# Down projection of a squared-ReLU MLP by one level of Strassen's scheme (Winograd's form, seven products), with the weight sums split over GpSimd and VectorE

## The chip, the cores and the metric

One Trainium2 chip, all 8 of its cores. Each core computes 2048 of the 16384 tokens (half of one sequence of 4096, with a halo of 128 tokens); the cores do not talk to each other. The metric is the device time of the slowest core in microseconds. One core has TensorE (PE), VectorE (DVE), ScalarE (ACT), GpSimd (POOL) and SyncE (SP), and DMA queues that SP and POOL feed. The kernel is written with one instruction stream for each engine and semaphores between them.

## What is computed

One decoder layer: attention with a sliding window beside a gated spatial MLP, then a channel MLP, each followed by a LayerNorm. The change touches only the last line's `@ w_down` and the LayerNorm behind it.

```python
D_MODEL = 1024; D_FF = 4096
def squared_relu_mlp(x, w_up, w_down):
    return jnp.square(jax.nn.relu(x @ w_up)) @ w_down
...
x = layer_norm(DEEPNORM_ALPHA * x + mixed, ln1_g[l], ln1_b[l])
x = layer_norm(DEEPNORM_ALPHA * x + squared_relu_mlp(x, w_up[l], w_down[l]), ln2_g[l], ln2_b[l])
```

## The kernel before

**Tiling.** A core works in two groups of 1024 tokens (`NG` = 2), a group being `NB` = 8 blocks of 128 tokens, or two halves `th` of 512 tokens. A group runs through stages: zv, zu, kv, q, attention with the gate and branch projections, the output projection with the first LayerNorm (`o_A` to `o_C`), and `mlp(0)` and `mlp(1)`, the two halves `fh` of the 4096 hidden features.

**mlp(fh).** First 32 up units (`up_unit`, L1161): one multiplies a 1024 x 128 slice of `w_up` with 512 tokens of `x1T` in 8 matmuls of 512 columns (helper `mm8`, L457) into one PSUM bank; ACT squares the bank into scratch, and DVE multiplies by (bank > 0) and writes bf16 into `hreg`, which is `reg3` for hidden features 0 to 7 (of 128) and `reg4` for 8 to 15. For fh = 0 the units run th outermost, and 12 of the 32 are already done among the output projection; for fh = 1 they run fi outermost. Then the down stage: for each block `d_A` (L1260) runs `dmm` (L1230) four times, 32 matmuls in all at L1237, into two PSUM banks: lhsT is a 128 x 128 piece of `hreg`, rhs 512 columns of a `w_down` tile. For fh = 0 one DVE operation over 1024 columns adds the banks to ALPHA times `x1` (f32, `reg1`). For fh = 1 one DVE operation (L1295) adds them to `x1` and sums the row, ACT squares (L1301), POOL raises to the power -0.5 (L1305), and `d_C` (L1309) applies scale and shift in two DVE operations over 1024 columns and stores the block from SP. Three blocks of the last group (`spread`) do the second of these as an ACT copy and two POOL additions. The very last block is cut into column pieces by `dcol` (L1244), and its pieces are evicted and measured one by one.

**Ring.** All weights go through `NSLOT` = 6 slots of 128 x 4096 bf16 (1 MB in SBUF), in the fixed order of `stream`. `ring_pump` (L473) issues the next load on POOL's queue as soon as a slot is released in the program; each load waits for the last reader of its slot. The up tiles of fh are followed by its four `w_down` tiles, each holding 512 hidden features x 1024 columns.

**Order.** Nothing is ordered by hand beyond the program order. `Prog.op` records each operation with its reads and writes; `schedule` (L95) is a planner that then orders every engine's stream by estimated costs, choosing at each step among the first 16 (PE), 8 (ACT), 12 (DVE), 6 (POOL) or 3 (SP) operations the one that can start first. It plans with the cost written at each operation (`timed`, `.cost`) and with fixed delays between engines; it knows nothing of ports that engines share. The order within an engine is fixed at build time. `alias_after` makes a new buffer in old memory wait for the old one's readers. PSUM has 8 banks of 128 x 512 f32, handed out in rotation by `bank`.

## Time and profile before

| | before |
|---|---|
| median of 3 runs | 1014.93 us (1014.80 to 1014.99) |
| span of the profiled execution, slowest core (6) | 1013.3 us |
| spans of the other cores | 1011.9 to 1012.8 us |
| busy PE / DVE / ACT / POOL | 993.8 / 589.0 / 355.2 / 102.6 us |
| granted TensorE clock, mean of the core | 0.995 |

The page is one profiled execution on the slowest core; its span runs from the first to the last instruction, 1.6 us less than the median time. Busy times are sums over the instructions of an engine. Matmuls overlap, so the mean length of one (379 ns) is not its share of PE's time. L457 is a helper, so its rows hold many stages; L1237 is the down projection alone. "idle before" is the time in which the engine stood still ahead of the instructions of a row, with the instruction that ended it.

### The profile page before, as it was taken

The page shows a single profiled execution, that of the slowest core. Times are in us where ns is not written, and L with a number is a line of the kernel's source. Part 1 is how long each engine was busy: PE and PEld are TensorE (multiplying, and loading weights), DVE is VectorE, ACT ScalarE, POOL GpSimd, SP SyncE. Part 2 cuts the span into 40 slices and gives each one's busy share as a digit, 9 for nine tenths or more (in the row PEclk, how much of TensorE's full clock was granted, in tenths as well). Part 3 has the DMA queues.
Part 4 walks back from the last instruction along what each step waited for, and adds up shares of the span by engine and source line. Part 5 has one row for each costly group of instructions (what it writes and reads, how often), then busy time and mean ns, then how long its engine had stood idle before and what let it go on. Part 6 is the DMA issues. An engine that isn't in the chain of part 4 may idle for free.

```text
span 1013.3 us, 16971 instructions; the slowest of 8 cores (1011.9 to 1013.3 us)
## 1 busy us (share of the span) xinstructions
PE 993.8 (98%) x5800; PEld 494.6 (49%) x5910; DVE 589.0 (58%) x1252; ACT 355.2 (35%) x557; POOL 102.6 (10%) x161
## 2 busy tenths in 40 slices
PE   8999999999999999999999999999999999999996
PEld 3446555544444444444444645555444444444443
DVE  4877688746785312434576738886496832134354
ACT  0447656621333200331124655665133430023222
POOL 4120000000110000001123000000010000010013
PEclk9999999999999999999999999999999999999998
DMA  9996243253787803953298422544276564087022
GB/s 158 180 187 117 34 77 60 43 146 83 137 142 154 150 2 47 161 83 84 83 168 152 69 42 43 95 74 83 69 150 117 90 125 77 1 127 123 1 83 84
DMA packets 20630, 98.85 MB, mean 98 GB/s; under 512 B 2369, under 2 KB 3265, under 8 KB 12098
## 3 DMA queue, kind: packets, MB, share of 16 engines
q0 software_dynamic: 13200, 73.14, 45.0%
q1 hardware_dynamic: 7346, 24.61, 7.2%
q8 instruction: 49, 0.80, 0.3%
q14 instruction: 35, 0.29, 0.1%
HBM read 162.50 MB, written 8.39 MB: 169 GB/s over the span
## 4 chain that ended last, share of the span: by engine, by line
PE 97%; issue 1%; DVE 1%; ACT 0%; DVEq 0%; ACTq 0%
PE ps L457 64%; PE ps L1237 21%; PE ps L723 3%; PE ps L1008 2%; PE ps L860 1%; PE ps L966 1%; PE ps L567 1%; PE ps L788 1%; PE ps L1060 1%; PE ps L1154 1%; PE ps L1250 1%; PE ps L1030 1%; PE ps L1029 1%; ACT reg L435 0%; DVE scr L438 0%
## 5 line engine op out<-in xcount | busy, mean ns | idle before, releaser
L457 PE MATMUL ps<-reg,ring 128*128 128x512 bf16 x1494 | 340.7, 379 | 3.1 <-DVE den L415 0.9
L457 PE MATMUL ps<-xT_s,ring 128*128 128x512 bf16 (+1 forms) x1066 | 245.4, 377 | 3.0 <-issue 1.6
L457 PEld LDWEIGHTS ps<-reg,ring 128*128 128x128 bf16 x1536 | 147.4, 98 | 172.5 <-issue 1.6
L1237 PE MATMUL ps<-ring,reg 128*128 128x512 bf16 x973 | 213.8, 379 | 1.0
L429 ACT ACTIVATE scr<-ps 128x512 f32<-128x512 f32 x128 | 76.4, 597 | 259.6 <-PE ps L457 253.1
L457 PEld LDWEIGHTS ps<-xT_s,ring 128*128 128x128 bf16 x1104 | 103.0, 98 | 114.8 <-issue 3.3
L1237 PEld LDWEIGHTS ps<-ring,reg 128*128 128x128 bf16 x992 | 97.1, 98 | 117.0
L418 DVE SCALAR_TENSOR_TENSOR reg<-ps,scr 128x512 bf16<-128x512 f32 x128 | 88.4, 690 | 111.1 <-ACT scr L429 110.9
L978 DVE CUSTOM_DVE_ANT_1 scr<-ps,lnbuf 128x384 f32<-128x384 f32 x128 | 68.2, 549 | 27.7 <-PE ps L966 26.1
L429 ACT ACTIVATE scr<-scr,amx 128x384 bf16<-128x384 f32 x128 | 71.2, 606 | 27.6 <-DVE amx L418 22.0
L429 ACT ACTIVATE scr<-ps,hgate 128x512 f32<-128x512 f32 x64 | 43.7, 683 | 82.5 <-PE ps L457 81.9
L418 DVE SCALAR_TENSOR_TENSOR reg<-reg,ps 128x1024 f32<-128x1024 f32 x16 | 19.5, 1221 | 90.4 <-PE ps L1237 90.4
L485 POOL DMA_DIRECT2D ring<-wst x62 | 34.2, 553 | 354.3 <-PE ps L457 165.0
L418 DVE SCALAR_TENSOR_TENSOR scr<-scr,lst,lnbuf 128x1024 f32<-128x1024 f32 (+1 forms) x47 | 57.7, 1234 | 6.9 <-POOL lst L1305 6.2
L457 PE MATMUL ps<-ring,reg 128*128 128x512 bf16 x252 | 57.7, 379 | 0.2
L655 POOL TENSOR_TENSOR lst<-lst,mhalf 128x1 f32<-128x1 f32 x33 | 24.9, 753 | 223.7 <-DVE lst L423 140.3
L1301 ACT ACTIVATE scr<-scr,lst 128x1024 f32<-128x1024 f32 x15 | 17.2, 1148 | 84.8 <-DVE lst L423 84.8
L418 DVE SCALAR_TENSOR_TENSOR scr<-scr,ps 128x512 f32<-128x512 f32 x32 | 22.0, 687 | 39.5 <-PE ps L457 39.2
L415 DVE TENSOR_TENSOR reg<-scr,reg 128x512 bf16<-128x512 f32 x64 | 42.8, 686 | 2.6
L457 PEld LDWEIGHTS ps<-ring,reg 128*128 128x128 bf16 x256 | 25.1, 98 | 30.2
L1295 DVE CUSTOM_DVE_ANT_0 scr<-reg,ps 128x1024 f32<-128x1024 f32 x15 | 18.3, 1221 | 27.0 <-PE ps L1237 27.0
L1008 PEld LDWEIGHTS ps<-identb,scr 128*128 128x128 bf16 x384 | 26.4, 98 | 14.0 <-issue 0.3
(107 smaller groups left out, 849.6 us busy)
## 6 DMA issues: line engine op xcount, KB each, us to landing
ring<-wst POOLq DMA_DIRECT2D x62, 1024.0 KB, 11.2
regK<-x SPq DMA_DIRECT2D x16, 512.0 KB, 6.4
...
lnbuf<-lnrep SPq DMA_DIRECT2D x4, 1024.0 KB, 10.2
xT_s<-xt POOLq DMA_DIRECT2D x2, 1024.0 KB, 21.9
ring<-wz POOLq DMA_DIRECT2D x2, 1024.0 KB, 10.6
...
```

What stands on the lines that cost most here:

```text
L415: return timed(P.op(eng, lambda e: e.tensor_tensor(out=out, in0=in0, in1=in1, op=op), reads=R, writes=W), dve_cost(out))
L418: return timed(P.op("dve", lambda e: e.scalar_tensor_tensor(out=out, in0=in0, scalar=scalar, in1=in1, op0=op0, op1=op1), reads=R, writes=W ...
L429: return timed(P.op("act", lambda e: e.activation(out=out, in_=in_, func=func, bias=bias, scale=scale), reads=R, writes=W), act_cost(out), ...
L457: r = e.matmul(out, lhsT=a, rhs=b, start=(k == 0), stop=(k == 7))
L485: timed(P.op("pool", (lambda dst, src: lambda e: e.dma_start(out=dst, in_=src))(dst, src), writes=[new], dma=True, chan=ring_chan[s]), 6.7)
L655: ahead(timed(P.op("pool", lambda e: e.tensor_tensor(out=t[:, 15:16], in0=t[:, 14:15], in1=mhalf[:, 0:1], op=ALU.pow), reads=[b, pv, C["mh ...
L723: r = e.matmul(ps[:, 4 * half + b4, :], lhsT=xp[th][:, k, b4 * 128:b4 * 128 + 128], rhs=wz[half][:, k, :], start=(k % 4 == 0), stop=(k % 4 ...
L978: o = P.op("dve", (lambda sub: lambda e: e.tensor_tensor_reduce(out=mv[:, sub], in0=ps[:, sb0:sb0 + 2, sub * 192:(sub + 1) * 192], in1=mk[ ...
L1008: r = e.transpose(out=PTp[:, (p_ * 3 + i) * 128:(p_ * 3 + i + 1) * 128], in_=c["p16"][:, p_, i * 128:(i + 1) * 128], identity=identb[:])
L1237: r = e.matmul(ps[:, b2 + half, :], lhsT=hreg[fi // 8][:, th, fi % 8, bb * 128:(bb + 1) * 128], rhs=wd[quarter][:, fi % 4, half * 512:(hal ...
L1295: P.op("dve", lambda e: e.tensor_tensor_reduce(out=r2, in0=xb_, in1=flat2(b2), scale=1.0, scalar=0.0, op0=ALU.add, op1=ALU.add, accum_out= ...
L1301: timed(P.op("act", lambda e: e.activation(out=sqs, in_=r2, func=AF.Square, bias=t[:, 1:2], scale=1.0, accum_out=t[:, 2:3]), reads=br2 + [ ...
```

## The change

Per pair of blocks i = p (tokens of th = 0) and j = p + 4 (th = 1) the product [A11 A12; A21 A22] x [B11 B12; B21 B22] is computed with seven block products. A11 is the activation of block i for hidden features 0 to 7 of the half (128 x 1024), A12 the same for 8 to 15, A21 and A22 those of block j. B11 and B12 are the left and right 512 columns of `w_down` for features 0 to 7, B21 and B22 for 8 to 15; the host packs the four `w_down` tiles of a half in that way, in the order (0,0), (0,1), (1,1), (1,0).

- Sums of activations, DVE, bf16, 128 x 1024, four a pair: S1 = A21 + A22 (into scratch), S3 = A11 - A21, S2 = S1 - A11, S4 = A12 - S2, the last three in place in `hreg`.
- Sums of weights, once per half and group, each in two instructions of 128 x 2048 bf16: T1 = B12 - B11 and T2 = B22 - T1 on DVE, T3 = B22 - B12 and T4 = B21 - T2 on POOL. For fh = 0 all but the second part of T4 are put among the last up units (`plan`, numbered by unit); for fh = 1 T1 and T3 are, while T2 and T4 lie in the memory of `x1T`, which up units read, and come in the first pair (`late`).
- Products, each 8 matmuls into one bank: A11 B11, A12 B21, (here the seventh product of the previous pair, A22 T4, if there is one), S1 T1, S2 T2, S4 B22, S3 T3. Three banks hold them; S2 T2, S3 T3 and A22 T4 accumulate on A11 B11 in bank B, S4 B22 on S1 T1 in bank E.
- Evictions, DVE, 512 columns, seven a pair instead of two of 1024: each adds a bank to its half of `x1`; in fh = 1 the last one of each half block also writes the row sum.
- In fh = 1 every block but the last now uses the ACT copy and two POOL additions in `d_C`, with a separate scratch buffer.
- In the last down stage of the core only pairs 0 to 2 are done so; blocks 3 and 7 are computed plainly.

The core of the diff:

```diff
+                def sums(out, in0, in1, op, R, W_, k0, eng="dve"):
+                    ks = slice(k0, k0 + 4)
+                    timed(P.op(eng, lambda e: e.tensor_tensor(out=out[:, ks], in0=in0[:, ks], in1=in1[:, ks], op=op), reads=R, writes=W_), 1.15 if eng == "dve" else 4.5)
...
+                    sums(T[which], in0, in1, ALU.subtract, R, B_T[which][part], part * 4, "pool" if which in (3, 4) else "dve")
+
+                plan = {19: (1, 0), 21: (1, 1), 27: (3, 0), 28: (3, 1), 29: (2, 0), 30: (2, 1), 31: (4, 0)} if fh == 0 else \
+                       {16: (1, 0), 18: (1, 1), 21: (3, 0), 23: (3, 1)}
+                u0 = 32 - len(ups)
+                for iu, (fi, th) in enumerate(ups, u0):
                     up_unit(fh, fi, th)
+                    if iu in plan:
...
+                late = [(4, 1)] if fh == 0 else [(2, 0), (2, 1), (4, 0), (4, 1)]
...
+                def prod(bk, A, R, wt, start):
                     def f(e):
                         r = None
-                        for fi in range(quarter * 4, quarter * 4 + 4):
-                            for half in halves:
-                                r = e.matmul(ps[:, b2 + half, :], lhsT=hreg[fi // 8][:, th, fi % 8, bb * 128:(bb + 1) * 128],
-                                             rhs=wd[quarter][:, fi % 4, half * 512:(half + 1) * 512], start=(fi == 0), stop=(fi == 15))
+                        for k in range(8):
+                            r = e.matmul(ps[:, bk, :], lhsT=A[:, k], rhs=wt[:, k], start=(start and k == 0), stop=(k == 7), skip_group_check=not start)
                         return r
-                    o = P.op("pe", f, reads=dsl[quarter][1] + [B_hT[fh][fi][th] for fi in range(quarter * 4, quarter * 4 + 4)],
-                             writes=[B_ps[b2 + h] for h in halves])
-                    o.cost = 0.864 * len(halves)
+                    timed(P.op("pe", f, reads=R, writes=[B_ps[bk]]), 8 * 0.216)
...
+                def asum(out, in0, in1, op, R, W_):
+                    timed(P.op("dve", lambda e: e.tensor_tensor(out=out, in0=in0, in1=in1, op=op), reads=R, writes=W_), 0.62)
...
+                def addto(blk, l, bk, final):
+                    xv, bx = x1[:, blk, l * 512:(l + 1) * 512], B_xh[blk][l]
+                    if fh == 0 and (blk, l) not in started:
+                        started.add((blk, l))
+                        stt(xv, xv, ALPHA, ps[:, bk, :], ALU.mult, ALU.add, [bx, B_ps[bk]], [bx])
+                    elif fh == 0 or not final:
+                        tt(xv, xv, ps[:, bk, :], ALU.add, [bx, B_ps[bk]], [bx])
+                    else:
+                        if rr[blk] is None:
+                            s = rot("st", NST)
+                            r2, br2 = h2(2 * rot("r2", 3))
...
+                def pair(p, before):
+                    i, j = p, p + 4
+                    a11, a12, a21, a22 = [quarter(th, h, p) for th in range(2) for h in range(2)]
+                    b11, b12, b21, b22 = [B_Q[fh][th][h][p] for th in range(2) for h in range(2)]
+                    bB, bD, bE = bank(), bank(), bank()
+                    asum(s1, a21, a22, ALU.add, hbufs(1, 0) + hbufs(1, 1) + [b21, b22], bs1)
+                    prod(bB, a11, hbufs(0, 0) + [b11] + weights(0, 0)[1], weights(0, 0)[0], True)
+                    asum(a21, a11, a21, ALU.subtract, hbufs(0, 0) + hbufs(1, 0) + [b11], [b21])
+                    prod(bD, a12, hbufs(0, 1) + [b12] + weights(1, 0)[1], weights(1, 0)[0], True)
+                    if before is not None:
+                        before()
+                    addto(i, 0, bB, False)
+                    asum(a11, s1, a11, ALU.subtract, bs1, [b11])
+                    while late and late[0][0] == 2:
+                        sum_T(*late.pop(0))
+                    addto(i, 0, bD, True)
+                    asum(a12, a12, a11, ALU.subtract, hbufs(0, 1) + [b11], [b12])
+                    while late:
+                        sum_T(*late.pop(0))
+                    prod(bE, s1, bs1 + bT(1), T[1], True)
+                    addto(j, 1, bE, False)
+                    prod(bB, a11, [b11] + bT(2), T[2], False)
+                    addto(i, 1, bB, False)
+                    prod(bE, a12, [b12] + weights(1, 1)[1], weights(1, 1)[0], False)
+                    addto(i, 1, bE, True)
+                    prod(bB, a21, [b21] + bT(3), T[3], False)
+                    addto(j, 1, bB, True)
+                    if fh == 1:
+                        moments(i)
+                        d_C(i)
+
+                    def finish():
+                        prod(bB, a22, hbufs(1, 1) + [b22] + bT(4), T[4], False)
+                        addto(j, 0, bB, True)
+                        if fh == 1:
+                            moments(j)
+                            d_C(j)
+                    return finish
...
+                        hh, bhh = h2(10)
+                        ahead(stt(hh, r2, t[:, 1:2], lnbuf[:, 0, :], ALU.add, ALU.mult, br2 + [B_st[s], B_ln], bhh), 0.2)
+                        act(r2, hh, AF.Copy, bhh + [B_st[s], B_rs[s]], br2, scale=t[:, 15:16])
+                        for half in range(2):
+                            hs = slice(half * 512, (half + 1) * 512)
+                            tt(r2[:, hs], r2[:, hs], lnbuf[:, 1, hs], ALU.add, [br2[half], B_ln], [br2[half]], eng="pool").cost = 1.2
...
+                before = None
+                for p in range(3 if last else 4):
+                    before = pair(p, before)
+                before()
+                if last:
+                    plain(3)
+                    plain(7)
                 else:
-                    for blk in range(NB):
-                        d_A(blk)
-                        d_C(blk)
+                    wd[0, 1][1].extend(bT(3))
...
-        slots += [tile(w_dn0[(fh * 4 + i) * 512:(fh * 4 + i + 1) * 512], 0, 1024) for i in range(4)]
+        slots += [tile(w_dn0[fh * 2048 + j * 1024:fh * 2048 + j * 1024 + 1024], l * 512, 512) for j, l in ((0, 0), (0, 1), (1, 1), (1, 0))]
```

## Rows read from the trace of the kernel before

**Rows 1.** The page: busy us of each engine, and the granted clock in 40 slices.

```profile
PE 993.8 (98%) x5800; PEld 494.6 (49%) x5910; DVE 589.0 (58%) x1252; ACT 355.2 (35%) x557; POOL 102.6 (10%) x161
...
PEclk9999999999999999999999999999999999999998
```

**Rows 2.** The page: chain that ended last, by engine, then by line.

```profile
PE 97%; issue 1%; DVE 1%; ACT 0%; DVEq 0%; ACTq 0%
PE ps L457 64%; PE ps L1237 21%; PE ps L723 3%; PE ps L1008 2%; PE ps L860 1%; PE ps L966 1%; PE ps L567 1%; PE ps L788 1%; PE ps L1060 1%; PE ps L1154 1%; PE ps L1250 1%; PE ps L1030 1%; PE ps L1029 1%; ACT reg L435 0%; DVE scr L438 0%
```

**Rows 3.** Busy us (count) by stage: down, up, down, zv, down, tail.

```profile
core 6: us, PE busy (x) PEld busy (x) DVE busy (x) ACT busy (x) POOL busy (x), PEclk, DMA share, GB/s
344.40:399.80 55.40, 55.14 (x253) 25.15 (x257) 9.32 (x9) 0.60 (x1) 2.11 (x4) 1.00 0.20 35
399.80:455.10 55.30, 55.04 (x253) 25.05 (x256) 22.66 (x32) 18.52 (x31) 2.34 (x4) 1.00 0.81 127
455.10:510.40 55.30, 55.04 (x253) 25.05 (x256) 28.84 (x43) 9.29 (x15) 12.24 (x11) 1.00 0.30 84
510.40:565.00 54.60, 54.34 (x267) 25.44 (x271) 38.64 (x65) 20.38 (x25) 12.40 (x16) 1.00 0.89 154
...
948.90:1004.30 55.40, 55.08 (x284) 26.72 (x286) 28.05 (x47) 12.73 (x18) 13.85 (x13) 1.00 0.14 58
1004.30:1013.30 9.00, 0.00 (x0) 0.00 (x0) 3.77 (x8) 0.00 (x0) 1.47 (x2) 0.64 0.30 117
```

**Rows 4.** Groups by line: busy us, mean ns of one | idle before.

```profile
L1237 PE MATMUL ps<-ring,reg 128*128 128x512 bf16 x973 | 213.8, 379 | 1.0
L1237 PEld LDWEIGHTS ps<-ring,reg 128*128 128x128 bf16 x992 | 97.1, 98 | 117.0
L418 DVE SCALAR_TENSOR_TENSOR scr<-scr,ps 128x512 f32<-128x512 f32 x32 | 22.0, 687 | 39.5 <-PE ps L457 39.2
```

**Rows 5.** The same view, shapes apart: bf16 and f32 on DVE.

```profile
L418 DVE SCALAR_TENSOR_TENSOR reg<-reg,ps 128x1024 f32<-128x1024 f32 x16 | 19.5, 1221 | 90.4 <-PE ps L1237 90.4
L438 DVE COPY scr<-ps 128x768 bf16<-128x768 bf16 x46 | 25.5, 553 | 12.9 <-PE ps L1008 12.8
L438 DVE COPY reg<-ps 128x1024 bf16<-128x1024 bf16 x12 | 8.2, 686 | 3.0 <-PE ps L1154 3.0
L444 DVE COPY regK<-ps 128x1024 f32<-128x1024 f32 x1 | 1.2, 1225 | 3.6 <-PE ps L576 3.6
L415 DVE TENSOR_TENSOR wsTb<-reg 128x1024 bf16<-128x1024 f32 x1 | 1.2, 1216 | 0.0
```

**Rows 6.** The same view: additions on POOL.

```profile
L415 POOL TENSOR_TENSOR scr<-scr,lnbuf 128x512 f32<-128x512 f32 x6 | 7.5, 1268 | 4.4 <-ACT scr L429 4.4
L994 POOL TENSOR_TENSOR bes<-negsink,amx 128x16 f32<-128x16 f32 x16 | 3.3, 209 | 171.7 <-DVE amx L418 85.1 <-DVE den L1043 68.5 <-ACT scr L429 18.2
```

**Rows 7.** Timeline of a second-half down stage: start us, us, what [idle before].

```profile
465.10 0.15 DVE L424 TENSOR_SCALAR lst<-lst 128x1 f32<-128x1 f32 x1 [1.44 <-ACT scr L1301]
465.22 1.28 DVE L418 SCALAR_TENSOR_TENSOR scr<-scr,lst,lnbuf 128x1024 f32<-128x1024 f32 x1
465.47 1.46 POOL L1305 TENSOR_TENSOR lst<-lst,mhalf 128x1 f32<-128x1 f32 x1 [8.69 <-DVE lst L424]
467.05 1.28 DVE L418 SCALAR_TENSOR_TENSOR scr<-scr,lst,lnbuf 128x1024 f32<-128x1024 f32 x1 [0.54 <-POOL lst L1305]
...
472.14 1.28 DVE L418 SCALAR_TENSOR_TENSOR scr<-scr,lst,lnbuf 128x1024 f32<-128x1024 f32 x1
472.43 1.39 POOL L1305 TENSOR_TENSOR lst<-lst,mhalf 128x1 f32<-128x1 f32 x1 [5.50 <-DVE lst L424]
```

**Rows 8.** Timeline: a POOL copy beside two DVE sums, then one alone.

```profile
86.92 1.28 DVE L415 TENSOR_TENSOR reg<-scr,reg 128x512 bf16<-128x512 f32 x2
...
87.46 1.21 POOL L871 COPY xT_s<-regK 128x512 bf16<-128x512 bf16 x1 [14.00 <-PE ps L788]
...
542.65 0.61 POOL L844 COPY regK<-xT_s 128x512 bf16<-128x512 bf16 x1
```

**Rows 9.** Timeline: from the last up unit into the first down stage.

```profile
344.44 15.92 PE L1237 MATMUL ps<-ring,reg 128*128 128x512 bf16 x72
344.81 0.60 ACT L429 ACTIVATE scr<-ps 128x512 f32<-128x512 f32 x1 [1.13 <-PE ps L457]
...
351.62 1.22 DVE L418 SCALAR_TENSOR_TENSOR reg<-reg,ps 128x1024 f32<-128x1024 f32 x1 [5.35 <-PE ps L1237]
```

**Rows 10.** Timeline of POOL: issues of ring loads.

```profile
324.50 0.57 POOL L485 DMA_DIRECT2D ring<-wst  x1 [19.11 <-PE ps L457]
331.40 0.53 POOL L485 DMA_DIRECT2D ring<-wst  x1 [6.34 <-PE ps L457]
338.31 0.53 POOL L485 DMA_DIRECT2D ring<-wst  x1 [6.37 <-PE ps L457]
345.21 0.53 POOL L485 DMA_DIRECT2D ring<-wst  x1 [6.38 <-PE ps L457]
...
441.92 0.76 POOL L485 DMA_DIRECT2D ring<-wz  x1 [13.30 <-PE ps L457]
456.03 0.75 POOL L485 DMA_DIRECT2D ring<-wz  x1 [13.35 <-PE ps L457]
```

**Rows 11.** The page: DMA issues, KB each, median us to landing.

```profile
ring<-wst POOLq DMA_DIRECT2D x62, 1024.0 KB, 11.2
```

**Rows 12.** Timeline near the end: POOL additions beside DVE.

```profile
993.78 0.55 POOL L1305 TENSOR_TENSOR lst<-lst,mhalf 128x1 f32<-128x1 f32 x1 [2.29 <-DVE lst L424]
...
995.77 2.50 POOL L415 TENSOR_TENSOR scr<-scr,lnbuf 128x512 f32<-128x512 f32 x2 [1.44 <-ACT scr L429]
...
997.40 1.22 DVE L1295 CUSTOM_DVE_ANT_0 scr<-reg,ps 128x1024 f32<-128x1024 f32 x1 [3.82 <-PE ps L1237]
```

More of the change, by code:

```diff
@@ L1219, in mlp, with weights @@
                         for th in range(2):
-                            Prog.alias_after([B_hT[1][fi][th]], [B_hT[0][fi][th]])
+                            Prog.alias_after([B_hT[1][fi][th]], [B_hT[0][fi][th]] + B_Q[0][th][fi // 8])
                     load_ln(1)
-                for fi, th in ups:
+                last = g == NG - 1 and fh == 1
+                wd = {}
+                def weights(j, l):
+                    if (j, l) not in wd:
+                        s, b_ = acquire((g, "dn", fh * 4 + {(0, 0): 0, (0, 1): 1, (1, 1): 2, (1, 0): 3}[j, l]))
+                        wd[j, l] = (s[:, :].rearrange("p (k n) -> p k n", k=8), b_)
+                    return wd[j, l]
@@ L1227, in mlp @@
-                wd = [s[:, :].rearrange("p (f n) -> p f n", f=4) for s, _ in dsl]
+                late = [(4, 1)] if fh == 0 else [(2, 0), (2, 1), (4, 0), (4, 1)]
                 dc = [dict() for _ in range(NB)]
-                def dmm(blk, b2, quarter, halves):
-                    th, bb = blk // 4, blk % 4
+                rr = [None] * NB
+                if fh == 0:
+                    s1, bs1 = h1(8)
+                else:
+                    s1, bs1 = h1(6)
+                s1 = s1.bitcast(BF16).rearrange("p (k t) -> p k t", k=8)
@@ new lines, in moments @@
+                def moments(blk, both=True):
+                    r2, br2, s, bsum = rr[blk]
+                    t, bst = lst[:, s, :], B_st[s]
+                    if both:
+                        ahead(ts(t[:, 1:2], t[:, 0:1], t[:, 3:4], ALU.add, bsum, [bst], -1.0 / D, ALU.mult))
+                    else:
+                        ahead(ts(t[:, 1:2], t[:, 0:1], -1.0 / D, ALU.mult, bsum, [bst]))
+                    bsq, = parts(1, [bst])
+                    sq_, bsq_ = h1(7 + rot("sqs", 2))
+                    timed(P.op("act", lambda e: e.activation(out=sq_.bitcast(BF16), in_=r2, func=AF.Square, bias=t[:, 1:2], scale=1.0, accum_out=t[:, 2:3]),
+                               reads=br2 + [bst], writes=bsq_ + [bsq]), 1.16)
+                    pv, B_rs[s] = parts(2, [bst])
+                    ahead(ts(t[:, 14:15], t[:, 2:3], 1.0 / D, ALU.mult, [bst, bsq], [pv], EPS, ALU.add))
+                    ahead(timed(P.op("pool", lambda e: e.tensor_tensor(out=t[:, 15:16], in0=t[:, 14:15], in1=mhalf[:, 0:1], op=ALU.pow),
+                                     reads=[bst, pv, C["mhalf"]], writes=[B_rs[s]]), 0.75), 1.0)
+                    dc[blk] = (r2, br2, s)
@@ L1250, in f @@
                             r = e.matmul(ps[:, bk, 0:n], lhsT=hreg[fi // 8][:, th, fi % 8, bb * 128:(bb + 1) * 128],
-                                         rhs=wd[fi // 4][:, fi % 4, c0:c0 + n], start=(fi == 0), stop=(fi == 15))
+                                         rhs=wd[fi // 8, l][0][:, fi % 8, o:o + n], start=(fi == 0), stop=(fi == 15))
                         return r
-                    timed(P.op("pe", f, reads=[b_ for _, bs_ in dsl for b_ in bs_] + [B_hT[fh][fi][th] for fi in range(16)], writes=[B_ps[bk]]),
-                          16 * 0.216 * n / 512)
@@ new lines, in plain @@
+                def plain(blk):
+                    b2 = bank2()
+                    th, bb = blk // 4, blk % 4
+                    s = rot("st", NST)
+                    t = lst[:, s, :]
+                    r2, br2 = h2(2 * rot("r2", 3))
+                    if blk < NB - 1:
+                        dcol(blk, b2, 0, 512)
+                        dcol(blk, b2 + 1, 512, 512)
+                        bsum = parts(1, [B_st[s]])
+                        P.op("dve", lambda e: e.tensor_tensor_reduce(out=r2, in0=x1[:, blk, :], in1=flat2(b2), scale=1.0, scalar=0.0, op0=ALU.add, op1=ALU.add,
+                                                                     accum_out=t[:, 0:1]),
+                             reads=B_xh[blk] + [B_ps[b2], B_ps[b2 + 1]], writes=br2 + bsum).cost = 1.16
+                        rr[blk] = (r2, br2, s, bsum)
+                        moments(blk, False)
+                    else:
+                        xb_ = x1[:, blk, :]
@@ L1345, in group @@
             mlp(1, [])
[L1346 to L1347 removed]
+            return {"vx": B_vl + B_vh, "bzv": B_bzn, "x1": B_xh, "x1T": B_x1T + B_T2 + B_T4, "tk": B_T1,
+                    "h": [[[B_hT[1][fi][th] for fi in range(h * 8, h * 8 + 8)] + B_Q[1][th][h] for th in range(2)] for h in range(2)]}
         carry = None
```

117 lines of the change are left out of this document (63 added, 54 removed).

## Prediction

> **What bounds the kernel now.** I read four views in this order. The busy shares and the slices [rows 1]: PE is busy 98% of the span at nearly full granted clock, DVE 58%, POOL 10%. The chain that ended last [rows 2]: 97% of it is PE work, 21% at line 1237, the down projection; no other engine holds more than 1%. So time is won only where PE gets less to do, and lost only where PE is made to wait. The table by stages [rows 3]: there are four down stages (two groups, two halves fh), about 55.3 us each, PE busy in all but 0.3 us of each; DVE is busy 9.3 us of 55.4 in the first-half stage and 28.8 in the second-half one, so it has room, but unequally. Last the costs of single operations [rows 4 to 6] and three places where POOL and DVE meet [rows 7, 8].
> The last matmul ends near 1004.3 us and 9 us of tail follow it (last row of rows 3). The span is 1013.3 and the median of the runs 1014.93, so 1.6 us lie around the span; I work on the span and add them.
>
> **What goes.** A down stage has 256 matmuls of 512 columns and lasts 55.3 us: 0.216 us each [rows 3]. Per pair of 128-token blocks (p and p + 4) before has 64, the change 7 products of 8, so 56, 12.1 us instead of 13.8. Three stages have four pairs, the last has three and does blocks 3 and 7 as before: 15 pairs x 8 x 0.216 = 25.9 us less PE work. Loading of weights (98 ns a matmul, beside PE) hides as now. The tail stays: block 7 is cut in the same pieces and DVE has two plain blocks, 13.8 us, to clear what it owes. Term: -25.9.
>
> **What DVE gets.** Before, a pair costs DVE two evictions of 1024 columns, 2 x 1.22 us. After, seven of 512 columns at 0.69 us (the shape of the third row of rows 4), 4.8, and four sums of 1024 bf16. No row shows a sum with bf16 on both sides in SBUF. Nearest: a bf16 copy of 1024 takes 0.69 against 1.22 in f32, and a f32 sum of 1024 takes 1.22 [rows 5]; I take 0.69, since width of type is what separates those rows, and keep 1.22 as the upper end. A pair then holds DVE for 4.8 + 2.8 = 7.6 us of 12.1 in a first-half stage (upper end 9.7): it fits. In a second-half stage LayerNorm is added; the change replaces its second 1.28 us operation by an ACT copy and two POOL adds, leaving 1.28 + 2 x 0.15 a block [rows 7] and four accumulator reads of 0.08: 7.6 + 3.5 = 11.1 us of 12.1 (upper end 13.2, more than PE's 12.1). So DVE has 8% to spare in these stages. ACT gets two 1.15 us operations and a 0.19 read a block, 5 us a pair: hidden. SP's 512 KB stores are the same ones. The stores of y wait for POOL's adds, nothing on PE waits for them.
> The weight sums T1 and T2 are 4 instructions of 2048 bf16 on DVE, 1.22 each by the slope of the rows 5 copies (0.55 at 768, 0.69 at 1024), 2.4 at the f32 rate. T1, and in the first half T2, fall under the up stage, where DVE is busy 0.41 of the time [rows 3] and a late eviction has eight PSUM banks, some 12 us, of cover: nothing.
>
> **Handoffs inside a pair.** Two products per pair write a bank whose eviction must be through one product after it was filled: product 5 (bank E, after one on bank B) and product 6 (bank B). One product is 8 x 0.216 = 1.73 us; PE to DVE takes 0.27 (the first block's 32 matmuls from 344.44 end at 351.35, DVE starts at 351.62 [rows 9]), the eviction 0.69, DVE back to another engine about 0.2 [rows 7]. 0.57 us are left, less than any operation that DVE may have begun. 30 such places. Below: 0 (the planner orders around them); above: 30 x 0.69, if DVE always has one ahead. I take 0.1 us each, 3 us, since DVE is 60% busy in one half and 90% in the other, but the planner knows these costs.
> **Start of a second-half down stage.** There T2 can only start when x1T has been read, at the end of up. Before the fourth product, due 5.2 us later, DVE has an eviction, T2 (2.4), three quarter sums and two evictions: 0.69 + 2.4 + 2.1 + 1.4 = 6.6 us, 1.4 too many. Twice; between 0 (PE takes a later product first) and 3.4; I take 2.
>
> **What POOL gets.** T3 and T4, four instructions of 2048 bf16 a stage. Its only large sums in the trace take 1.27 us for 512 f32; 16 elements take 0.21 [rows 6]. By that slope 4.4 us, by proportion 5.1. POOL also issues the ring's loads, so up to 9 us of sums may stand before one. It is early enough: the fh = 1 up weights that are issued at 338 and 345 are used only in the stage that begins at 399.8, and the next group's, issued at 442 and 456, from 510.4 [rows 3, 10]: nothing. T3 needs the third down slot, issued 324.5 and landed about 11 us later (the median landing time [rows 10, 11]), thus about 336: T3 runs till 345, and T4 behind it till about 354. In the second-half stages T3 is done well inside up, and T4 follows T2, from about 2 us after the start for 9 us. T4 is wanted 13.8 us after a stage's start (after eight products): its own time is hidden. What it does to DVE is not.
> **POOL against DVE.** The row to read is the power of one element, 0.55 us when DVE is idle [rows 12], 1.46 and 1.39 when it begins 0.25 us into a DVE operation with two SBUF inputs: it ends 0.43 us after that operation does [rows 7]. And a POOL copy of 512 takes 1.21 beside two such DVE sums, 0.61 without [rows 8]. So POOL is held for the rest of a DVE operation with two SBUF inputs. The mirror case, DVE beginning one while POOL works, is not in the trace: POOL's big adds meet only DVE operations that read PSUM or one SBUF tensor, and these keep their 1.22 us [rows 12]. All quarter sums have two SBUF inputs, and so has LayerNorm's operation.
> The Trainium skill speaks against this change here: SBUF — State Buffer, "Who interferes with whom", says that the pair of ports is taken for a whole instruction by whichever of the two begins first and that the other fully waits. The trace agrees in the one direction it shows; by the rule a quarter sum would stand behind a whole 4.4 us piece.
> My price, from rows alone: per stage the two pieces of T4 cover the first 9 to 11 us of the first pair, when products 3, 4 and 5 each want a fresh quarter sum. Lower end 0, if DVE passes. Upper end: two pieces less PE's slack of about one sum each, 2 x 3.5 = 7 us a stage, 28 in all. I take 2.2 us a stage, 8.8, because sums that come together pass together as the two DVE sums of rows 8 did, and because some begin before the piece. The LayerNorm adds (two of 1.27 a block, 14 blocks) can each hold a DVE operation at most 1.27: 0 to 8 in all (DVE's own slack covers the rest), I take 2.
> **Sum.** -25.9 + 3 + 2 + 8.8 + 2 = -10.1. Span 1003.2, time 1004.8; I say 1005.
>
> **Rivals.**
> 1. DVE is not held by POOL. Then only 3 + 2 are charged: -20.9, 994 us (990.5 with no charge at all, 999 with twice the charge). For it: every DVE row keeps its length to 1%. Against: the port is plainly shared [rows 7, 8].
> 2. POOL's pieces hold DVE whole: 28 + 2 + 3 + 4 - 25.9 = +11, 1026 us, slower. The one mechanism is the first pair of each stage, PE idle at products 3 to 5 behind a quarter sum that waits for T4. It turns the sign once a piece costs PE more than (25.9 - 7) / 8 = 2.4 us. Its span: 1017 to 1026.
> 3. DVE becomes the bound because bf16 sums run at the f32 rate: 13.2 - 12.1 = 1.1 us x 7 pairs = 7.7, and 2.4 more at the starts: 1015, no change. Against: the copies [rows 5].
> 4. The change does less than it says (slots land late, the planner orders PE so that it waits anyway, DVE's debt spills into the next group's zv stage where it is 71% busy [rows 3]): 3 to 6 us on the forecast, 1008 to 1011.
>
> **How the numbers follow.** Forecast (1000 to 1010) 0.43; rival 1 0.25; rival 2 0.16; rival 3 0.08; rival 4 0.08. Faster by over 0.2% (below 1012.9) takes the forecast, rivals 1 and 4 and a little of 3: 0.77. Slower (above 1017): 0.18. Within: 0.05. 0.2% is about what a measurement of this kernel tells from no change. The range leaves out the best fifth of rival 1 and most of rival 2: 992 to 1017.
>
> **What would show it.** PE busy should fall from 993.8 by about 25.9 whatever happens; if not, the product count is wrong. Idle before PE products in the down stages, released by DVE quarter sums, should be 2 us a stage and sit in the first pair; if it is 7, rival 2; if near 0, rival 1. The bf16 sums should last 0.69 us (1.22: rival 3) and POOL's pieces 4.4. DVE busy in a second-half down stage should be near 45 us of a stage of 51. The forecast is wrong if PE waits in every pair alike, which would mean the handoffs or DVE's load and not POOL, or if waits turn up in up stages, which would mean late slots.

## The result and the profile after

| | before | after |
|---|---|---|
| median of 4 runs | 1014.87 us (1014.78 to 1014.99) | 1024.97 us (1024.30 to 1026.12) |
| ratio, 95% interval | | 1.0101 (1.0085 to 1.0116) |
| span of the profiled execution | 1013.3 us | 1022.8 us |
| matmul weight loads recorded | 5910 | 5790 |
| time of DVE / POOL in work | 589.0 / 102.6 us | 705.4 / 195.8 us |

The change makes the kernel 10 us slower. The forecast was 1005 with a range of 992 to 1017; what came is rival 2, which was put at 1026. Executions in which the cores of one die show a lower granted clock and a longer time are left out of every median here (1 of 10 in `e4`, 5 of 6 in `e5`, 1 of 4 in `e9` and in `e11`). The page of after, its busy times, its clock and the top of its chain, against [rows 1, 2]:

```profile
PE 983.7 (96%) x5790; PEld 484.0 (47%) x5790; DVE 705.4 (69%) x1405; ACT 368.6 (36%) x569; POOL 195.8 (19%) x201
...
PEclk9999999999999899999999999999999998999997
...
PE 93%; DVE 4%; issue 1%; ACT 0%; POOL 0%; POOLq 0%; DVEq 0%; ACTq 0%
```

120 weight loads are gone, the 15 x 8 matmuls that were to go. But the chain now holds 4% of DVE, and the clock has two slices at 8. The table of PE's waits says where (line waited at, engine and tile waited for; us in total, times, longest):

```profile
PE ps L1307 <- DVE scr L1312: 19.5, 4, 6.9
...
PE ps L1307 <- DVE reg L1312: 1.6, 2, 0.8
```

L1307 is a product, L1312 a quarter sum (one of S1 to S4). Nearly all of the wait is four waits for `scr`, which is S1 of the first pair, once in each down stage. The timeline of the first one (start us, us, what, idle before):

```profile
344.37 3.62 PE L1307 MATMUL ps<-ring,reg 128*128 128x512 bf16 x16
344.79 0.57 POOL L485 DMA_DIRECT2D ring<-wst  x1
345.38 4.07 POOL L1245 TENSOR_TENSOR scr<-ring,scr 128x2048 bf16<-128x2048 bf16 x1
346.20 8.40 DVE L1312 TENSOR_TENSOR scr<-reg 128x1024 bf16<-128x1024 bf16 x1
349.39 0.57 POOL L485 DMA_DIRECT2D ring<-wst  x1
349.98 4.06 POOL L1245 TENSOR_TENSOR scr<-ring,scr 128x2048 bf16<-128x2048 bf16 x1
354.84 3.48 PE L1307 MATMUL ps<-regK,scr 128*128 128x512 bf16 x8 [6.86 <-DVE scr L1312]
...
358.16 1.89 PE L1307 MATMUL ps<-scr,reg 128*128 128x512 bf16 x8
```

L1245 are the two pieces of T4. S1, 0.68 us of work elsewhere, begins 0.8 us into the first piece and ends 0.56 us after the end of the second (354.04). The product S1 T1 waits 6.86 us for it. In a second-half stage each piece holds one sum, and on this core PE waits 3.08 and 0.79:

```profile
458.42 4.05 POOL L1245 TENSOR_TENSOR reg<-ring,reg 128x2048 bf16<-128x2048 bf16 x1 [0.31 <-DVE reg L1245]
459.32 3.69 DVE L1312 TENSOR_TENSOR scr<-reg 128x1024 bf16<-128x1024 bf16 x1
...
463.27 2.98 PE L1307 MATMUL ps<-regK,scr 128*128 128x512 bf16 x8 [3.08 <-DVE scr L1312]
...
464.30 4.37 POOL L1245 TENSOR_TENSOR reg<-ring,reg 128x2048 bf16<-128x2048 bf16 x1 [1.83 <-DVE reg L1245]
465.29 3.93 DVE L1312 TENSOR_TENSOR reg<-scr,reg 128x1024 bf16<-128x1024 bf16 x1
...
469.36 1.89 PE L1307 MATMUL ps<-reg 128*128 128x512 bf16 x8 [0.79 <-DVE reg L1312]
```

The 0.79 us understate the second hold. The two products between the waits ran partly at the lower clock (the first took 2.98 us). On core 6 of the same execution they ran at full clock, and PE waited longer behind them:

```profile
460.95 1.89 PE L1307 MATMUL ps<-regK,scr 128*128 128x512 bf16 x8 [3.07 <-DVE scr L1312]
...
467.05 1.89 PE L1307 MATMUL ps<-reg 128*128 128x512 bf16 x8 [2.48 <-DVE reg L1312]
```

From the first of these products to the third it is 6.10 us there and 6.09 on core 5. So the two holds cost 3.08 + 6.09 - 2 x 1.73 = 5.7 us of such a stage at either clock.

The same by stretches on core 5, with PE's busy time first (the columns of rows 3):

```profile
344.40:403.20 58.80, 51.94 (x234) 23.05 (x233) 37.38 (x46) 1.19 (x2) 11.74 (x9) 0.94 0.32 55
346.00:354.84 8.84, 1.99 (x10) 0.71 (x8) 8.74 (x3) 0.00 (x0) 8.01 (x3) 0.80 0.90 160
354.84:358.16 3.32, 3.32 (x9) 1.14 (x10) 2.84 (x5) 0.00 (x0) 0.00 (x0) 0.51 0.97 155
358.16:403.20 45.04, 45.04 (x210) 20.44 (x209) 25.11 (x38) 0.60 (x1) 2.15 (x4) 1.00 0.17 29
456.58:514.60 58.02, 54.01 (x241) 23.56 (x240) 53.79 (x83) 17.46 (x23) 30.49 (x23) 0.97 0.23 64
...
951.28:1008.00 56.72, 52.48 (x265) 24.70 (x263) 47.06 (x78) 16.11 (x21) 28.64 (x21) 0.97 0.12 47
1008.00:1022.80 14.80, 0.00 (x0) 0.00 (x0) 4.87 (x9) 1.15 (x1) 3.96 (x4) 0.57 0.27 107
```

Behind the first stall PE has no idle time for the rest of the stage (45.04 of 45.04). Right after the stall the granted clock is 0.51, the lower of the two levels (1.2 GHz), for 3.32 us. The next product begins only then, where the eight matmuls of this one take 8 x 0.216 = 1.73 us at 2.4 GHz: some 1.6 us more.

**Where the 35 us are.** An ideal of 1013.3 - 25.9 = 987.4 stands against a span of 1022.8. A stage of 224 matmuls should last 48.4 us. The first one lasts 58.8, less 1.7 for eight matmuls of the next stage that the planner moved into it: 8.7 too long (6.9 idle, 1.6 of slow clock). The third has nearly the same idle time (6.5). The second, 58.0 less 3.5 for 16 moved matmuls, is 6.1 too long (5.7 of it behind the two held sums). The last takes 56.7 us for the 265 recorded matmuls that take 50.9 in `e7` (experiment 5), so it is 5.8 too long. The tail behind the last matmul, which ends at 1008.0, grew from 9.0 [rows 3] to 14.8. Together, with the third stage put at 8.7 as well, 2 x 8.7 + 6.1 + 5.8 + 5.8 = 35.1.

### The profile page after: what moved, and what is told of

Read it like the earlier page. It is cut to its first block, busy times and chain, and to the rows that moved or that the text cites. A ratio compares the mean times of both kernels' runs of the same rounds, so it can differ in the third digit from the quotient of the medians.

```text
span 1022.8 us, 17271 instructions; the slowest of 8 cores (1018.4 to 1022.8 us)
## 1 busy us (share of the span) xinstructions
PE 983.7 (96%) x5790; PEld 484.0 (47%) x5790; DVE 705.4 (69%) x1405; ACT 368.6 (36%) x569; POOL 195.8 (19%) x201
## 4 chain that ended last, share of the span: by engine, by line
PE 93%; DVE 4%; issue 1%; ACT 0%; POOL 0%; POOLq 0%; DVEq 0%; ACTq 0%
PE ps L457 64%; PE ps L1307 16%; PE ps L723 3%; DVE scr L1312 2%; PE ps L1008 2%; PE ps L860 1%; PE ps L966 1%; PE ps L1358 1%; DVE reg L1312 1%; PE ps L1029 1%; PE ps L1030 1%; PE ps L567 1%; PE ps L788 1%; PE ps L1154 1%; PE ps L1060 1%
## 5 line engine op out<-in xcount | busy, mean ns | idle before, releaser
L457 PE MATMUL ps<-reg,ring 128*128 128x512 bf16 x1536 | 345.0, 379 | 0.0
L457 PE MATMUL ps<-xT_s,ring 128*128 128x512 bf16 x1104 | 250.7, 377 | 0.0
L457 PEld LDWEIGHTS ps<-reg,ring 128*128 128x128 bf16 x1536 | 147.5, 98 | 172.4 <-issue 1.6
L457 PEld LDWEIGHTS ps<-xT_s,ring 128*128 128x128 bf16 x1104 | 103.0, 98 | 114.8 <-issue 3.3
L1307 PE MATMUL ps<-ring,reg 128*128 128x512 bf16 x456 | 103.8, 383 | 0.0
L1307 PEld LDWEIGHTS ps<-ring,reg 128*128 128x128 bf16 x456 | 45.1, 99 | 55.6 <-issue 3.3
L457 PE MATMUL ps<-ring,reg 128*128 128x512 bf16 x256 | 57.9, 379 | 0.0
L1307 PE MATMUL ps<-regK,scr 128*128 128x512 bf16 x120 | 33.6, 430 | 19.5 <-DVE scr L1312 19.5
L418 DVE SCALAR_TENSOR_TENSOR scr<-scr,lst,lnbuf 128x1024 f32<-128x1024 f32 (+1 forms) x35 | 46.5, 1338 | 2.4 <-DVE lst L424 1.6
L415 DVE TENSOR_TENSOR reg<-scr,reg 128x512 bf16<-128x512 f32 x64 | 42.8, 686 | 3.0 <-DVE den L415 0.4
L415 POOL TENSOR_TENSOR scr<-scr,lnbuf 128x512 f32<-128x512 f32 x30 | 40.9, 1380 | 18.3 <-ACT scr L429 18.3
L415 DVE TENSOR_TENSOR reg<-reg,ps 128x512 f32<-128x512 f32 x45 | 30.4, 683 | 17.2 <-PE ps L1307 17.2
L457 PEld LDWEIGHTS ps<-ring,reg 128*128 128x128 bf16 x256 | 25.0, 98 | 30.2
L1343 ACT ACTIVATE scr<-scr,lst 128x1024 bf16<-128x1024 f32 x15 | 17.2, 1148 | 58.8 <-DVE lst L424 56.7
## 6 DMA issues: line engine op xcount, KB each, us to landing
ring<-wst POOLq DMA_DIRECT2D x62, 1024.0 KB, 10.8
```

What stands on the lines that cost most here:

```text
L415: return timed(P.op(eng, lambda e: e.tensor_tensor(out=out, in0=in0, in1=in1, op=op), reads=R, writes=W), dve_cost(out))
L418: return timed(P.op("dve", lambda e: e.scalar_tensor_tensor(out=out, in0=in0, scalar=scalar, in1=in1, op0=op0, op1=op1), reads=R, writes=W ...
L457: r = e.matmul(out, lhsT=a, rhs=b, start=(k == 0), stop=(k == 7))
L1307: r = e.matmul(ps[:, bk, :], lhsT=A[:, k], rhs=wt[:, k], start=(start and k == 0), stop=(k == 7), skip_group_check=not start)
L1343: timed(P.op("act", lambda e: e.activation(out=sq_.bitcast(BF16), in_=r2, func=AF.Square, bias=t[:, 1:2], scale=1.0, accum_out=t[:, 2:3]), ...
```

## The experiments

All are made from the changed kernel, and each ratio stands against runs of the kernel before on the same chip. The medians of before on the chips used lie within 0.2 us of each other, so times are subtracted from one another as well.

**1. All weight sums on DVE.**

```diff
-    sums(T[which], in0, in1, ALU.subtract, R, B_T[which][part], part * 4, "pool" if which in (3, 4) else "dve")
+    sums(T[which], in0, in1, ALU.subtract, R, B_T[which][part], part * 4, "dve")
```

> All four weight sums on DVE, nothing else changed. Port theory (a quarter sum on DVE, which reads two SBUF tensors, stands behind every POOL sum that reads SBUF until that one ends): the first-half down stages lose their 7 us of idle PE and the slow clock after it, the second-half ones most of theirs, no DVE sum of 1024 lasts over 0.8 us outside LayerNorm's POOL adds; 996 to 1003 us. DVE-load theory (DVE has too much work in the down stages, and POOL's sums only add waits of their own): DVE gets 4 x 4.9 us more of it, the stages stay as long as they are, 1020 us or more.

Measured: 1001.65 us (999.57 to 1002.80), ratio 0.9868 (0.9853 to 0.9883): 23.3 us less than the changed kernel, and faster than before, as the port theory said. The same place in its timeline:

```profile
344.25 3.62 PE L1307 MATMUL ps<-ring,reg 128*128 128x512 bf16 x16
...
348.00 0.69 DVE L1312 TENSOR_TENSOR scr<-reg 128x1024 bf16<-128x1024 bf16 x1
348.95 1.89 PE L1307 MATMUL ps<-regK,scr 128*128 128x512 bf16 x8 [1.08 <-DVE scr L1312]
```

S1 takes its 0.69 us. DVE now has eight weight sums of 1.22 us a stage instead of four, and the product waits 1.08 us. What was moved to POOL to relieve DVE cost far more than it took away.

**2. Only T4 on DVE, T3 still on POOL.**

```diff
-    sums(T[which], in0, in1, ALU.subtract, R, B_T[which][part], part * 4, "pool" if which in (3, 4) else "dve")
+    sums(T[which], in0, in1, ALU.subtract, R, B_T[which][part], part * 4, "pool" if which == 3 else "dve")
```

> Only T4 goes to DVE; T3 stays on POOL, where it falls into the up stages. Port theory: within 2 us of the kernel with all four on DVE, 996 to 1004, since only T4 meets the quarter sums. DVE-load theory: between that kernel and the change, and better than with all four on DVE.

Measured: 1004.90 us (1004.32 to 1005.17), ratio 0.9901 (0.9887 to 0.9916). So of the 23.3 us, T4 on POOL costs 20.1 and T3, inside the up stage, 3.3. The expectation that T3 costs nothing (within 2 us of experiment 1, at most 1004) was missed. T3 holds DVE's weight sums one after another, so that S1 comes late in the stage behind it and its product waits 2.60 us, against 1.08 in experiment 1 (timeline):

```profile
333.83 10.05 POOL L1245 TENSOR_TENSOR ring<-ring 128x2048 bf16<-128x2048 bf16 x2 [3.01 <-DMA ring<-wst]
335.46 4.49 DVE L1245 TENSOR_TENSOR scr<-ring,regK 128x2048 bf16<-128x2048 bf16 x1
341.67 3.29 DVE L1245 TENSOR_TENSOR scr<-ring,scr 128x2048 bf16<-128x2048 bf16 x1
...
348.60 0.69 DVE L1312 TENSOR_TENSOR scr<-reg 128x1024 bf16<-128x1024 bf16 x1
```

**3. Is it POOL's work in the way, or its reading?** Both runs keep all sums on DVE and give POOL extra work at T4's two places in both stages of the second group, into memory that nothing reads. First two writes of constants, 1.8 us each (`e3`):

```diff
+    if which == 4 and g == NG - 1:
+        def mset(e):
+            e.memset(xT[:, 5120:7168], 0.0)
+            return e.memset(xT[:, 7168:9216], 0.0)
+        timed(P.op("pool", mset, reads=R, writes=B_x[1]), 4.5)
```

> All sums on DVE; in the second group's two down stages POOL fills unused memory with zeros (two fills of 128x2048 bf16) at the two places where it had T4's parts. It reads no SBUF. Port theory with reading as what holds: as the kernel with all sums on DVE, within 2 us. If any POOL work holds DVE: 14 us more than that kernel, because both stages of that group go back to what the change shows.

Then T4's own subtraction a second time, result unused (`e4`):

```diff
+    if which == 4 and g == NG - 1:
+        ks = slice(part * 4, part * 4 + 4)
+        sv = xT[:, 5120 + part * 2048:7168 + part * 2048].rearrange("p (k n) -> p k n", k=4)
+        timed(P.op("pool", lambda e: e.tensor_tensor(out=sv, in0=in0[:, ks], in1=in1[:, ks], op=ALU.subtract), reads=R, writes=B_x[1]), 4.5)
```

> All sums on DVE; in the second group's two down stages POOL does T4's subtraction a second time into unused memory, and nobody waits for it. DVE's work is the same as with all sums on DVE. Port theory: the second group's down stages are held as in the change, its first group's are not: 12 to 16 us more than the kernel with all sums on DVE. DVE-load theory: no difference to it.

Measured: 1000.94 us (ratio 0.9864, 0.9848 to 0.9881) with the writes, the same as experiment 1; 1012.44 (0.9981, 0.9971 to 0.9992) with the subtractions, 10.8 more than experiment 1 for one group of two, so some 22 for both, near the 20.1 of experiment 2. That is a little under the 12 to 16 expected, and far from the nothing of the DVE-load theory. Timeline, first with the writes:

```profile
830.66 1.80 POOL L1277 MEMSET xT_s<- 128x2048 bf16 x1
831.72 0.69 DVE L1317 TENSOR_TENSOR scr<-reg 128x1024 bf16<-128x1024 bf16 x1
```

then with the subtractions, at the start of that stage and of the one after it:

```profile
827.64 10.03 POOL L1278 TENSOR_TENSOR xT_s<-ring,scr 128x2048 bf16<-128x2048 bf16 x2 [3.01 <-DMA ring<-wst]
...
829.28 4.48 DVE L1245 TENSOR_TENSOR scr<-ring,scr 128x2048 bf16<-128x2048 bf16 x1
...
835.66 2.56 DVE L1316 TENSOR_TENSOR scr<-reg 128x1024 bf16<-128x1024 bf16 x1
...
838.47 3.46 PE L1311 MATMUL ps<-regK,scr 128*128 128x512 bf16 x8 [4.62 <-DVE scr L1316]
...
941.97 4.05 POOL L1278 TENSOR_TENSOR xT_s<-ring,reg 128x2048 bf16<-128x2048 bf16 x1 [28.11 <-DVE reg L1245]
942.87 3.69 DVE L1316 TENSOR_TENSOR scr<-reg 128x1024 bf16<-128x1024 bf16 x1
...
946.82 2.93 PE L1311 MATMUL ps<-regK,scr 128*128 128x512 bf16 x8 [3.01 <-DVE scr L1316]
```

S1 passes a POOL instruction that only writes, in its usual 0.69 us. Beside one that reads it takes 3.69, as in the changed kernel, although nobody needs POOL's result. So neither T4's lateness nor POOL's queue is the cause; DVE is held by POOL's reading. The Trainium skill has this as a rule (SBUF — State Buffer, "Who interferes with whom": a DVE instruction with two SBUF inputs contends with a GpSimd instruction that reads SBUF, not with one that only writes). These runs agree: 0.69 against 3.69 us.

**4. T4's two pieces back to back.** In the changed kernel a ring load is issued between them. Here the second piece follows the first at once, and the load comes behind.

```diff
-                plan = {19: (1, 0), 21: (1, 1), 27: (3, 0), 28: (3, 1), 29: (2, 0), 30: (2, 1), 31: (4, 0)} if fh == 0 else \
+                plan = {19: (1, 0), 21: (1, 1), 27: (3, 0), 28: (3, 1), 29: (2, 0), 30: (2, 1), 31: (4, 0, 1)} if fh == 0 else \
...
-                        sum_T(*plan[iu])
+                        sum_T(*plan[iu][:2])
+                        if len(plan[iu]) == 3:
+                            sum_T(4, 1)
...
-                late = [(4, 1)] if fh == 0 else [(2, 0), (2, 1), (4, 0), (4, 1)]
+                late = [] if fh == 0 else [(2, 0), (2, 1), (4, 0), (4, 1)]
```

> The change, with both parts of T4 in the first-half stages directly behind each other on POOL; the ring load that POOL issued between them comes after them. DVE's order is the same. If the issue between the parts kept DVE's waiting quarter sum out (it lasts 8.4 us in the change, over both parts), the sum now slips in between: 3 to 4 us, and the next one is held instead by the second part; PE's fourth product starts about 1.5 us earlier in each of the two stages, 1022 us. If the issue has nothing to do with it, the sum still lasts about 8 us and the time stays at 1025.

Measured in one execution: 1023.28 us, between the two times expected, so only the trace can decide. The timeline of a first-half stage:

```profile
345.92 8.80 DVE L1314 TENSOR_TENSOR scr<-reg 128x1024 bf16<-128x1024 bf16 x1
346.10 8.06 POOL L1245 TENSOR_TENSOR scr<-ring,scr 128x2048 bf16<-128x2048 bf16 x2
...
354.97 3.57 PE L1309 MATMUL ps<-regK,scr 128*128 128x512 bf16 x8 [7.47 <-DVE scr L1314]
```

S1 is again held until 0.56 us after the end of the second piece. So the gap between the pieces is not what keeps it held. In this trace S1's record even begins 0.18 us before POOL's; spans on POOL are rough in the profile, so that does not decide which began first. And DVE does slip between two POOL pieces elsewhere: in `e4` the DVE subtraction of 829.28 ends at 833.76, while the two pieces take 10.03 us together instead of 8.1. Why S1 of a first-half stage doesn't is open.

**5. LayerNorm's additions.** The sums on DVE and, besides, LayerNorm's last step back to two DVE operations (`e7`), which leaves POOL nothing that reads much. The scratch buffer `hh` goes with them:

```diff
-                        hh, bhh = h2(10)
-                        ahead(stt(hh, r2, t[:, 1:2], lnbuf[:, 0, :], ALU.add, ALU.mult, br2 + [B_st[s], B_ln], bhh), 0.2)
-                        act(r2, hh, AF.Copy, bhh + [B_st[s], B_rs[s]], br2, scale=t[:, 15:16])
-                        for half in range(2):
-                            hs = slice(half * 512, (half + 1) * 512)
-                            tt(r2[:, hs], r2[:, hs], lnbuf[:, 1, hs], ALU.add, [br2[half], B_ln], [br2[half]], eng="pool").cost = 1.2
+                        sp_ = False
+                        hh, bhh = h2(10) if sp_ else (r2, br2)
+                        ahead(stt(hh, r2, t[:, 1:2], lnbuf[:, 0, :], ALU.add, ALU.mult, br2 + [B_st[s], B_ln], bhh), 0.2 if sp_ else 0.0)
...
+                            stt(r2, r2, t[:, 15:16], lnbuf[:, 1, :], ALU.mult, ALU.add, br2 + [B_st[s], B_rs[s], B_ln], br2)
```

> All weight sums on DVE, and LayerNorm's shift too: d_C in its old form of two DVE operations for every block, no ACT copy, no POOL adds, so POOL reads no large tile in the down stages. If what is left in the second-half stages comes from the POOL adds (they hold DVE sums for up to 1.3 us, and a block's buffer until the adds and the store are through): 994 to 998. If DVE's load is the bound there (it now has 12.3 us of work per pair for 12.1 us of PE): 1001 to 1006.

Measured: 996.94 us (995.34 to 997.43), ratio 0.9822 (0.9807 to 0.9837), the best of the study. Then the same LayerNorm edit with T3 and T4 left on POOL (`e10`):

> The changed kernel with the old form of LayerNorm's last step (two DVE operations of 1024 columns, no POOL additions); POOL keeps both weight sums, T3 and T4. If the two uses that the change makes of POOL cost independently, this gains what the same edit gained without weight sums on POOL, 1001.65 - 996.94 = 4.7 us, plus part of the 4.8 us of tail: 1016 to 1020, still slower than before. If the weight sums are only dear because the LayerNorm additions fill POOL and DVE around them, most of the loss goes: 1005 or less. The stall of the first-half stages (6.9 us behind S1 in the first pair) has no LayerNorm near it, so I expect it to stay at 6.9.

Measured: 1027.00 us (1025.45 to 1027.33), ratio 1.0117 (1.0101 to 1.0133). The four corners:

| | LayerNorm adds on POOL | on DVE |
|---|---|---|
| T3, T4 on POOL | 1024.97 | 1027.00 |
| T3, T4 on DVE | 1001.65 | 996.94 |

Moving the additions gains 4.7 us where all sums stand on DVE. Where T3 and T4 are on POOL it gains nothing; that it loses 2.0 is not clear, since the two intervals overlap (1.0085 to 1.0116 and 1.0101 to 1.0133). My expectation of 1016 to 1020 was wrong: the two costs are not independent. Last down stage, `e10` first, then `e7` (columns of rows 3; PE first, DVE third):

```profile
954.82:1014.24 59.42, 51.09 (x265) 24.19 (x263) 50.61 (x83) 8.83 (x14) 15.98 (x8) 1.00 0.13 54
```

```profile
930.36:981.30 50.94, 50.63 (x265) 24.24 (x263) 43.74 (x80) 9.29 (x15) 7.84 (x6) 1.00 0.13 52
981.30:993.80 12.50, 0.00 (x0) 0.00 (x0) 8.78 (x17) 0.00 (x0) 1.47 (x2) 0.67 0.32 126
```

The same 265 matmuls take 59.4 us in one and 50.9 in the other. In `e7` DVE has 7.2 us to spare and PE 0.3 idle. In `e10` PE idles 8.3 us: 3.08 and 2.48 behind the two held sums, and 2.65 behind an eviction (L1330) just ahead of its last 16 matmuls. DVE is busy 6.9 us longer, about what two sums held as in the changed kernel's second stage add (3.69 + 3.93 less 2 x 0.68 = 6.3; its 12 sums of the stage take 14.38 us instead of 8.2). The table of PE's waits of `e10`:

```profile
PE ps L1307 <- DVE scr L1312: 20.1, 4, 7.3
PE ps L1307 <- DVE reg L1312: 5.6, 3, 2.5
PE ps L1358 <- DVE lst L1330: 2.7, 1, 2.7
```

The 5.6 us at sums in place look like 4.0 more than the changed kernel's 1.6, but most of that is the clock: on this core both second-half stages ran at full clock behind the 3.08 us stall, so that PE waited 2.48 at the next sum in place of 0.79, and got to the product behind it after the same 6.09 us (see the section on the result). The 2.7 at the eviction come with a shorter tail: last stage and tail together are 70.9 us here and 71.5 in the changed kernel. What the 4.7 us were in experiment 1 the waits do show: there PE waits 4.4 us at evictions (L415) and 2.3 at sums in place, in `e7` 0.5 and 0.7, and sums beside POOL's additions last up to 1.8 us. The changed kernel has no wait at evictions that the same edit could give back. Why it has none is not shown.

**6. Three smaller questions.** Seven products only in the two first-half stages, sums on DVE, the second halves and LayerNorm as before (`e8`, `if fh == 1:` all blocks plain):

> Seven products only in the two first-half down stages, sums on DVE; the second-half ones plain, with 32 matmuls a block and d_C as before the change. Saves 2 x 32 matmuls: 1014.9 - 13.8 + about 1 = 1002 if a first-half stage costs nothing but its start. If it is within 1.5 us of the kernel with all sums on DVE everywhere, then seven products in the second-half stages gain nothing there.

Measured: 1004.09 us, ratio 0.9897 (0.9882 to 0.9911): 10.7 of the 13.8 us that 8 pairs x 1.73 promise, 2 less than expected. It is 2.4 us behind experiment 1, so by these medians the second halves bring 2.4 us there; with `e7` the seven pairs of the second halves bring another 7.2 of 12.1.

A fourth buffer for LayerNorm's rows in `e7`, so that evictions never wait for a store of y (`e9`, `h2((0, 2, 4, 10)[rot("r2", 4)])` for `h2(2 * rot("r2", 3))`):

> As the kernel with sums and LayerNorm on DVE, with a fourth 1024-wide buffer for blocks on their way to the store. If evictions wait for a buffer: 2 to 5 us less than that kernel. If DVE's load is the bound: no difference to it within 1 us.

Measured: 1000.17 us, ratio 0.9852 (0.9833 to 0.9872), 3 us worse than `e7`, which neither branch expected. The trace has a wait that `e7` has not, `PE ps L457` on a DVE addition, 3.6 us, in the next group's first stage. The planner had built another order. What a fourth buffer is worth by itself, this doesn't say.

`e7` with the ACT and POOL form in blocks 4 to 6 of the last group only, as before the change (`e11`):

> All sums on DVE, and LayerNorm's last step as two DVE operations except in blocks 4 to 6 of the last group, which take the ACT copy and two POOL additions as in the kernel before. The run with all LayerNorm work on DVE (996.94) has 12.5 us of tail behind its last matmul, 5 of them a queue of LayerNorm operations on DVE, against 9.0 before. If that queue is what lengthens the tail, three blocks less on DVE give 2 to 3.5 us: 993.5 to 995. If the POOL additions cost DVE as much as they relieve it, as in the second-half stages, 996 to 998.

Measured: 997.32 us, ratio 0.9828 (0.9807 to 0.9849), the same as `e7`. Stretches as in experiment 5:

```profile
932.40:985.60 53.20, 51.11 (x265) 24.07 (x263) 45.08 (x82) 12.62 (x18) 14.69 (x12) 1.00 0.12 50
985.60:995.50 9.90, 0.00 (x0) 0.00 (x0) 5.39 (x11) 0.00 (x0) 2.76 (x3) 0.65 0.40 159
```

The tail falls from 12.5 to 9.9 us and the stage grows by 2.3, so nothing is won. That is what the second branch said, but its reason is not shown: only two sums of the stage are held (0.97 and 1.57 us instead of 0.69), and the longest wait of PE, 1.23 us, ends with a sum that is not. Why the stage grew is not settled.

## Why the prediction was wrong

**The step that failed is the term for T4 on POOL**, 2.2 us a stage between ends of 0 and 7. By experiment 2 T4 on POOL costs 20.1 us in all, where 8.8 stood in the sum. In the changed kernel PE's idle time behind quarter sums is 21.1 us (19.5 + 1.6); with the slow clock the holds take some 8.5 us of a first-half stage and 5.7 of a second-half one. That is more than 20.1, since without T4 on POOL some waits for the same sums stay (3.7 + 2.3 us in experiment 2). The upper end, 2 x 3.5, fits the idle time of a first-half stage within 0.2 us: both pieces less the slack. The middle had been taken for two reasons, and both fell. "Sums that come together pass together": rows 8 show DVE beginning first and POOL waiting; the case here is the mirror, which no row showed. "Some begin before the piece": POOL's pieces cover 8.7 of the stage's first 9.7 us, and S1 is the very first sum, so it had no chance to. Where two ends are far apart and one row shows the lock in the other direction, the symmetric lock was the nearer reading, and the chance of 0.16 for it was too low. That its 1026 us came within 1 us is in part luck: it had 28 us for T4 where experiment 2 gives 20.1, and nothing for T3 or a longer tail, which made up for it.

T4 alone would have moved the forecast only to 1016. The 20.2 us between forecast and result are 11.3 for T4 (20.1 - 8.8), 3.3 for T3, 2.7 for LayerNorm's additions (4.7 - 2, measured without POOL's sums) and 3.0 for the rest: `e7` saves 17.9 of the 25.9, so 8.0 is charged where 5 stood for handoffs and starts, and 3.5 of that is its longer tail.

**Terms that were smaller than their part in it.** The slow clock behind the stall, some 1.6 us in each first-half stage, was in no case of mine. The tail was said to stay; it grew by 5.8 us. One of the five operations in the first row below is 1024 wide: it is an earlier block's (by the order of the program block 3's), which the planner placed among block 7's four, and its two POOL additions end the work on the engines:

```profile
1009.36 3.93 DVE L418 SCALAR_TENSOR_TENSOR scr<-scr,lst,lnbuf 128x512 f32<-128x512 f32 x5
...
1013.35 2.48 POOL L415 TENSOR_TENSOR scr<-scr,lnbuf 128x512 f32<-128x512 f32 x2 [2.84 <-ACT scr L429]
```

T3 was priced at nothing and cost 3.3. LayerNorm's additions were priced at 2 and cost 4.7 where nothing else held DVE; they are 15 blocks' and not 14. And the prediction's time without any charge, 990.5, should read 1014.9 - 25.9 = 989.0.

**A term that was too dear.** Handoffs inside a pair, 3 us: in the 45 us of a first-half stage behind the stall PE has no idle, and in `e7` the down stages' waits add up to 1.7 us. DVE's own load is not the bound either: the bf16 sums take 0.69 us, and the last stage of `e7` lasts 50.94 us with 43.74 of DVE, so rival 3 is out.

**What held.** The groups of L1312 and L1245, against the 0.69, 1.22 and 4.4 us that were estimated (the first row is of `e7`, where nothing is held):

```profile
L1312 DVE TENSOR_TENSOR scr<-reg x15: 681/684/693, 346.4 to 955.3; 128x1024 bf16<-128x1024 bf16 x15
```

```profile
L1245 DVE TENSOR_TENSOR regK<-ring x8: 1215/1221/1226, 320.3 to 920.5; 128x2048 bf16<-128x2048 bf16 x8
...
L1245 POOL TENSOR_TENSOR scr<-ring,scr x4: 4057/4061/4067, 345.4 to 844.4; 128x2048 bf16<-128x2048 bf16 x4
```

The waits sit in the first pair of each stage and are released by DVE quarter sums, as the test for rival 2 said. And rival 1's sum, 994 us, is near what the kernel does once POOL's sums and additions are gone: 996.94, with a tail 3.5 us longer than assumed.

**A test that was badly put.** PE's busy time should fall from 993.8 by 25.9. It fell by 10.1, and in `e7`, where PE hardly waits, by 17.0 (976.8). The busy time of before is some 6 us too low, since 110 of its 5910 matmuls have no record: in the first 340 us, which the change doesn't touch, it shows 334.3 us busy and `e7` 337.3. And the changed kernel's own is too high by the slow stretches, 983.7 - 976.8 = 6.9, near the 1.6 to 1.8 us that the slow clock adds in each of the four down stages. The count of weight loads, 5910 to 5790, is the clean test.

**Open.** Why one DVE sum is held over two POOL pieces and another gets in between; why LayerNorm's additions cost nothing that shows beside T3 and T4 on POOL; how much of the second halves' missing 5 us (7.2 of 12.1) is the longer tail and how much DVE's order.
